# The last expert round also takes up to 32 further rows of its expert, by fp32 products from raw weights

### Which function is being tuned?

```python
D_MODEL, D_FF, N_EXPERTS, TOP_K = 1024, 2816, 8, 2
def swiglu(x, wg, wu, wd):
    return (jax.nn.silu(x @ wg) * (x @ wu)) @ wd

def moe(x, w_router_l, wg, wu, wd):
    logits = (x @ w_router_l).astype(jnp.float32)
    top_v, top_i = lax.top_k(logits, TOP_K)
    gates = jax.nn.softmax(top_v, axis=-1)
    combine = jnp.sum(jax.nn.one_hot(top_i, N_EXPERTS, dtype=jnp.float32) * gates[..., None], axis=-2)
    combine = combine.astype(x.dtype)
    out = jnp.zeros_like(x)
    for e in range(N_EXPERTS):
        out = out + combine[..., e:e + 1] * swiglu(x, wg[e], wu[e], wd[e])
    return out

# layer 0: recurrent/conv mixer, then a dense SwiGLU; layer 1: attention, then moe; both passes, then rmsnorm
```

### What was edited?

The list of rounds looks for an expert that has more than 128 and at most 160 rows (its number must be above 0). If there is one, its second chunk is dropped from the list and its first chunk is put last. In the last round TensorE also takes 32 rows that follow the first 128, with the tokens as a stationary operand of 32 columns: gate and up products of 128 weight columns each, written to four groups of 32 partitions, and down products of 512 columns. The first six units take the split weights in two passes, the others the raw fp32 weights in one, seven units ahead of the main products. ScalarE and VectorE make SiLU and the product for these rows too, and the final one-hot product gets one more product for each half of a token tile (six in all). Nothing of this is skipped where no expert qualifies; its one-hot columns then match no token.

```diff
+OVER = 32
+SPLIT_EXTRA = BLOCK
+EXTRA_AHEAD = BLOCK + 1
+EXTRA_SILU = {0: 0, 1: 1, **{GU_AT[j] + 3 - EXTRA_AHEAD: j for j in range(2, len(E_BLOCKS))}}
+EXTRA_TURN = {1: 1, **{u: j for u, j in EXTRA_SILU.items() if j >= 2}}
+EXTRA_COPY = {1: 0, **{u + 1: j for u, j in EXTRA_TURN.items()}}
+EXTRA_END = ROUND - EXTRA_AHEAD
+EXTRA_BANK = [6, 7, 6, 6, 6, 6]
+LAST_HOT = 32
...
+            ordered(pool.memset(extra_hot[:, :, :], 0.0))
+            for t in range(TILES):
+                dst, tmp_hot = (extra_hot[:, t, 0:5 * OVER], got[:, 0, 0:5 * OVER])
+                dst, tmp_hot = ([v[:, 2 * OVER * n:2 * OVER * n + OVER] for n in range(3)] for v in (dst, tmp_hot))
+                iota = k_sb[:, C_IOTA + P:C_IOTA + P + OVER]
+                for n in range(3):
+                    for k in range(2):
+                        ordered(pool.tensor_scalar((dst, tmp_hot)[k][n], iota, over_at[:, 3 * k + t:3 * k + t + 1],
+                                                   w12[:, k, t:t + 1], ALU.is_equal, ALU.mult))
+                    ordered(pool.tensor_tensor(dst[n], dst[n], tmp_hot[n], ALU.add))
             pool.sem_inc(last_hot_ok, 1)
+            row = pool.value_load(over[0:1, bass.ds(last + LIST_ROW, 1)], min_val=0, max_val=EXPERTS * P * TILES - P)
+            for n in range(4):
+                pool.dma_start(extra_rows[OVER * n:OVER * (n + 1), :],
+                               e_rows[bass.ds(row + P, OVER), 2 * P * n:2 * P * (n + 1)]).then_inc(extra_in, 16)
...
+            def extra_silu(j):
+
+                w = P if j < len(E_BLOCKS) - 1 else P // 2
+                act.wait_ge(extra_gu_ps, j + 1)
+                if j:
+                    act.wait_ge(extra_h_ps, j)
+                act.activation(extra_gu[0:w, :], ps[0:w, EXTRA_BANK[j], 0:P], ACT.Silu).then_inc(extra_silu_ok, 1)
...
+                    if is_last and u == 0:
+                        act.wait_ge(extra_ps, 1)
+                        act.activation(extra_x, ps[:, 6, 0:2 * P], ACT.Copy).then_inc(extra_x_ok, 1)
+                    if is_last and u in EXTRA_COPY:
+                        j = EXTRA_COPY[u]
+                        act.wait_ge(extra_h_ps, j + 1)
+                        act.activation(extra_h[j % 2], ps[:, EXTRA_BANK[j], 0:P], ACT.Copy).then_inc(extra_h_ok, 1)
+                    if is_last and u in EXTRA_SILU and u:
+                        extra_silu(EXTRA_SILU[u])
+                    if is_last and u == EXTRA_END:
+                        act.wait_ge(extra_down, 1)
+                        act.activation(extra_y, ps[:, 7, :], ACT.Copy).then_inc(extra_y_ok, 1)
+                    if is_last and u == LAST_HOT + 1:
+                        act.wait_ge(last_ps, 1)
+                        act.activation(last_turned, ps[:, 6, 0:TILES * P], ACT.Copy)
+                        act.activation(hot_turned(0), ps[:, 7, 0:TILES * P], ACT.Copy)
+                        act.activation(hot_turned(1), ps[:, 0, 0:TILES * P], ACT.Copy).then_inc(last_t_ok, 1)
+                        act.activation(small[0:1, 24:25], k_sb[0:1, 0:1], ACT.Sqrt)
...
+            pick, first_, second = chosen[:, 0:8], flag[:, 0:8], flag[:, 8:16]
+            for t in range(1, TILES):
+                ordered(dve.tensor_scalar(flag[:, 8 * t:8 * t + 8], cnt_f, P * t + 0.5, None, ALU.is_gt))
+            ordered(dve.scalar_tensor_tensor(out=pick, in0=cnt_f, scalar=P + OVER + 0.5, in1=second,
+                                             op0=ALU.is_lt, op1=ALU.mult))
+            ordered(dve.tensor_tensor(pick, pick, e_iota, ALU.mult))
+            ordered(dve.tensor_reduce(top_e, pick, AX_X, ALU.max))
+            ordered(dve.scalar_tensor_tensor(out=pick, in0=e_iota, scalar=top_e, in1=pick, op0=ALU.is_equal, op1=ALU.mult))
+            ordered(dve.tensor_scalar(first_, pick, 0.5, None, ALU.is_lt))
+            ordered(dve.tensor_tensor(second, second, first_, ALU.mult))
+            ordered(dve.tensor_scalar(has_over, top_e, 0.5, None, ALU.is_gt))
             ordered(dve.tensor_tensor_scan(upto, ones[:, 0:more], flag, 0.0, ALU.mult, ALU.add))
-            ordered(dve.scalar_tensor_tensor(out=place, in0=upto, scalar=float(EXPERTS), in1=flag,
-                                             op0=ALU.add, op1=ALU.mult))
-            ordered(dve.tensor_scalar(place, place, -1.0, None, ALU.add))
-            nth_round = k_sb[:, C_IOTA + EXPERTS:C_IOTA + ROUNDS_MAX]
+            n_extra = upto[:, more - 1:more]
...
+            ordered(dve.tensor_tensor(n_last, n_extra, has_over, ALU.add))
+            ordered(dve.tensor_tensor(place, upto, flag, ALU.mult))
+            ordered(dve.tensor_scalar(pick, pick, 0.5, n_last, ALU.is_gt, ALU.mult))
+            ordered(dve.tensor_tensor(place[:, 0:8], place[:, 0:8], pick, ALU.add))
+            nth_round = k_sb[:, C_IOTA + 1:C_IOTA + 1 + ROUNDS_MAX]
...
-            ordered(dve.tensor_scalar(over[0:1, LIST_N:LIST_N + 1], upto[0:1, more - 1:more], float(EXPERTS), None,
-                                      ALU.add))
-            ordered(dve.tensor_scalar(over[0:1, LIST_LAST:LIST_LAST + 1], upto[0:1, more - 1:more],
-                                      float(EXPERTS - 1), None, ALU.add))
...
+            ordered(dve.tensor_copy(over[0:1, LIST_N:LIST_N + 1], n_last[0:1, :]))
+            ordered(dve.tensor_scalar(over[0:1, LIST_LAST:LIST_LAST + 1], n_last[0:1, :], -1.0, None, ALU.add))
...
+                    if is_last and u in EXTRA_SILU:
+                        j = EXTRA_SILU[u]
+                        w = P if j < len(E_BLOCKS) - 1 else P // 2
+                        dve.wait_ge(extra_silu_ok, j + 1)
+                        dve.tensor_tensor(extra_gu[0:w, :], extra_gu[0:w, :], ps[0:w, EXTRA_BANK[j], P:2 * P],
+                                          ALU.mult).then_inc(extra_gu_ok, 1)
...
+                        if is_last and n + BLOCK < ROUND:
+                            dve.wait_ge(*extra_done(n + BLOCK))
...
+            def extra_product(c, weights, first_part, last_part):
+
+                kind, j, n = E_UNITS[c]
+                if kind == "down":
+                    wt = by_f(weights)
+                    nf = E_BLOCKS[j] // 256
+                    for ff in range(nf):
+                        f = n * nf + ff
+                        for hf in range(2):
+                            q = 2 * (f % 2) + hf
+                            ins = pe.matmul(ps[OVER * q:OVER * (q + 1), 7, :], extra_h[j % 2][:, OVER * f:OVER * (f + 1)],
+                                            wt[:, ff, hf * 512:(hf + 1) * 512], start=(j == 0 and f < 2),
+                                            stop=(j == len(E_BLOCKS) - 1))
+                    return ins
+                at_ = 0 if kind == "gate" else P
+                wt = by_k(weights)
+                for kk in range(4):
+                    ci = 4 * n + kk
+                    xt = extra_x[:, ci % 2 * P + ci // 2 * OVER:ci % 2 * P + ci // 2 * OVER + OVER]
+                    for q in range(E_BLOCKS[j] // P):
+                        ins = pe.matmul(ps[OVER * q:OVER * (q + 1), EXTRA_BANK[j], at_:at_ + P], xt, wt[:, kk, q * P:(q + 1) * P],
+                                        start=(ci == 0 and first_part), stop=(ci == KC - 1 and last_part))
+                return ins
+
+            def extra_unit(c, i):
+
+                kind, j, n = E_UNITS[c]
+                if c < SPLIT_EXTRA:
+                    pe.wait_ge(lo_ok, i * ROUND + (SPLIT_BASE + c + 1))
+                    extra_product(c, high_part(c).bitcast(F32), True, False)
+                    ins = extra_product(c, low_part(c).bitcast(F32), False, True)
+                else:
+                    at_, value = unit_full(c)
+                    pe.wait_ge(at_, i * (16 * SLOT_FILLS) + value)
+                    if kind == "down" and n == 0:
+                        pe.wait_ge(extra_h_ok, max(j + 1, 2))
+                    if kind == "gate" and n == 0 and j >= 2:
+                        pe.wait_ge(extra_h_ok, j)
+                    ins = extra_product(c, raw(c), True, True)
+                if c:
+                    ins.then_inc(extra_done(c)[0], 1)
+                return ins
+
+            def extra_turn(j):
+
+                w = P if j < len(E_BLOCKS) - 1 else P // 2
+                pe.wait_ge(extra_gu_ok, j + 1)
+                turn(ps[:, EXTRA_BANK[j], 0:w], extra_gu[0:w, :]).then_inc(extra_h_ps, 1)
+
             def one_round(i, is_last):
 
                 pe.wait_ge(xgt_d, i + 1)
+                if is_last:
+                    pe.wait_ge(extra_in, 16 * 4)
+                    for n in range(2):
+                        ins = turn(ps[:, 6, n * P:(n + 1) * P], extra_rows[:, n * P:(n + 1) * P])
+                    ins.then_inc(extra_ps, 1)
                 for u in range(ROUND):
                     kind, j, n = E_UNITS[u]
+                    if is_last and u == 1:
+                        extra_turn(0)
+                    if is_last and 3 <= u < EXTRA_END:
```

(101 more changed lines are left out.)

### Where does the old version spend its time?

The page is one execution under the profiler, slowest core; times in us unless marked ns, Lnnn a source line. Parts: engine busy times, 40 slices in busy tenths (PEclk is TensorE's granted clock), DMA queues, the critical chain, the costliest instruction groups (busy, mean ns, idle before and its releaser), DMA issues.

```text
span 1743.0 us, 21355 instructions
## 1 busy us (share of the span) xinstructions
PE 1649.4 (95%) x7958; PEld 1294.1 (74%) x7958; DVE 1083.8 (62%) x1010; ACT 907.8 (52%) x957; POOL 140.9 (8%) x96
## 2 busy tenths in 40 slices
PE   4999998999998799999799999999999999999996
PEld 2455536888887799784688888888888888888875
DVE  1424124343333442452787979898898979797997
ACT  2252114233232422320576868687777778686863
POOL 2000000200000000000150000000000000000275
PEclk8999998999999899999699999999999999999999
DMA  9979943683322720600798999999999999999992
GB/s 348 338 250 332 322 156 125 236 325 103 121 101 96 163 101 21 222 1 1 271 358 300 397 356 393 359 393 390 358 393 358 395 354 397 354 396 355 396 390 76
DMA packets 241711, 470.66 MB, mean 270 GB/s; under 512 B 29180, under 2 KB 72408, under 8 KB 241656
## 3 DMA queue, kind: packets, MB, share of 16 engines
q1 hardware_dynamic: 227808, 435.19, 69.2%
q0 software_dynamic: 7920, 28.41, 4.4%
q10 hardware_dynamic: 5928, 6.30, 1.2%
HBM read 446.76 MB, written 23.11 MB: 270 GB/s over the span
## 4 chain that ended last, share of the span: by engine, by line
PE 86%; DVE 6%; issue 3%; ACT 3%; DMA 1%; SPq 0%; DVEq 0%; ACTq 0%
PE ps L1950 28%; PE ps L1963 13%; PE ps L1740 11%; PE ps L1707 6%; PE ps L1757 5%; PE ps L1615 4%; PE ps L1796 4%; DVE e_lo L1459 4%; PE ps L1723 2%; PE ps L1897 2%; PE ps L1640 2%; PE ps L1834 2%; PE ps L1865 1%; PE ps L1816 1%; ACT e_hi L1070 1%
## 5 line engine op out<-in xcount | busy, mean ns | idle before, releaser
L1459 DVE TENSOR_TENSOR e_lo<-e_raw,e_hi 128x2048 fp32r<-128x2048 f32 (+1 forms) x324 | 690.4, 2161 | 95.3 <-ACT e_hi L1070 92.4
L1070 ACT ACTIVATE e_hi<-e_raw 128x2048 fp32r<-128x2048 f32 (+1 forms) x324 | 569.2, 1772 | 105.9 <-PE ps L1950 83.8
L1950 PE MATMUL ps<-e_hi,e_x 128*128 128x512 f32 (+1 forms) x1728 | 509.0, 374 | 2.6 <-DVE e_x L1524 2.6
L1950 PEld LDWEIGHTS ps<-e_hi,e_x 128*128 128x128 f32 x1728 | 315.8, 188 | 58.7 <-issue 2.8
L1950 PE MATMUL ps<-e_lo,e_x 128*128 128x512 f32 (+1 forms) x864 | 321.1, 372 | 0.0
L1963 PE MATMUL ps<-e_hi,e_h 128*128 128x512 f32 x792 | 223.5, 392 | 6.2 <-DVE e_h L1565 6.2
L1950 PEld LDWEIGHTS ps<-e_lo,e_x 128*128 128x128 f32 x864 | 162.9, 189 | 27.2
L1740 PE MATMUL ps<-split,hi_x 128*128 128x512 f32 (+1 forms) x576 | 171.7, 383 | 5.4 <-DVE lo_x L1330 5.4
L1963 PEld LDWEIGHTS ps<-e_hi,e_h 128*128 128x128 f32 x792 | 146.8, 188 | 38.7 <-DVE e_lo L1459 9.4
L1963 PE MATMUL ps<-e_lo,e_h 128*128 128x512 f32 x396 | 122.2, 390 | 0.0
L1740 PEld LDWEIGHTS ps<-split,hi_x 128*128 128x128 f32 x576 | 103.7, 190 | 24.8 <-issue 5.6
(11 more groups left out here) (279 smaller groups left out, 1825.7 us busy)
## 6 DMA issues: line engine op xcount, KB each, us to landing
e_raw<-in_moe_w_gate_dram SPq DMA_DIRECT2D x90, 1024.0 KB, 11.6
e_raw<-in_moe_w_up_dram SPq DMA_DIRECT2D x90, 1024.0 KB, 12.0
e_raw<-in_moe_w_down_dram SPq DMA_DIRECT2D x90, 1024.0 KB, 11.8
ring<-in_w_mod_dram SPq DMA_DIRECT2D x36, 1024.0 KB, 7.6
mod_extra<-in_w_mod_dram SPq DMA_DIRECT2D x12, 1024.0 KB, 7.3
e_rows<-route POOLq DMA_DIRECT2D x8, 1536.0 KB, 24.5
ring<-in_w_qkv_dram SPq DMA_DIRECT2D x6, 2048.0 KB, 8.8
ring<-in_w_in_dram SPq DMA_DIRECT2D x5, 2048.0 KB, 12.2
```

The lines of the kernel that those rows point to most:

```text
L1070: act.activation(high_part(c), raw(c), ACT.Copy).then_inc(hi_ok, 1)
L1459: dve.tensor_tensor(low_part(c), raw(c), high_part(c).bitcast(F32), ALU.subtract).then_inc(lo_ok, 1)
L1950: ins = pe.matmul(out, e_x[:, xt, ci, :], wt[:, kk, :], start=(ci == 0 and m == 0), stop=(ci == KC - 1 and m == 2))
```

### What were the times without the change?

| what | value |
|---|---|
| median of 3 runs | 1749.2 us (1746.12 to 1751.58) |
| profiled execution, its own time | 1744.54 us |
| its span in the trace | 1743.0 us |
| PE busy | 1649.4 us (95%) |
| VectorE (DVE) busy | 1083.8 us (62%) |
| ScalarE (ACT) busy | 907.8 us (52%) |
| granted TensorE clock, mean | 0.977 |
| expert gate/up products (L1950) on the chain that ended last | 28% |
| expert down products (L1963) on that chain | 13% |

### What happened to the run time?

Faster: a run takes 1.2% less time than it did.

The kernel takes 1727.3 us (median of 4 runs, 1725.9 to 1728.3) where the one before takes 1747.7 us (median of 4 runs, one more than in the table of the kernel before): ratio 0.9884, 95% interval 0.9867 to 0.99. That is 20.4 us less, a third of the 61 us that were forecast. The profiled execution's span went from 1743.0 to 1726.2 us, 16.8 us less.

The account below looks back on a forecast made before the run. TensorE was taken to set the time, with DMA at its limit too in looped rounds. Dropping one round gives -94.7 us; 22.4 + 6.6 + 7 - 3 us of work in the last adds 33: 1688 us, range 1669 to 1714.

Parts of the forecast that it names:

- The round that goes: Expert rounds before the last: if an expert qualifies, one looped round of nine goes, 94.7 us, all on the path.
- the products' price: Last round: 448 products of 128 columns at 50 ns, 22.4 us, and 44 of 512 at 151 ns, 6.6 us.
- the small terms: Transposes, six final products, longer list and small waits add some 7 us; last-round waits now covered give 3 back.
- the forecast's lowest price for 128 columns: Last round, gate and up: a quarter of 151 ns, 38 ns for each product; 50 ns was taken.
- That these products lie on the path: Last round: PE is busy for 93.3 of 96.9 us, so nearly all the added work lengthens the path.
- a longer list: List of rounds: its extra work, counted with transposes, six final products and small waits in some 7 us.
- TensorE's one wait there before the change: Last round: waits that PE's extra work now covers, giving 3 us back.
- the forecast's sentence on DMA's room: Last round: DMA has room, at 0.82, so the raw units should be there in time.
- the dearest case thought of for the products: Last round, gate and up: 130 ns for a 128-column product, from a transpose without overlap (8.3 / 64).

### Why the forecast had the direction right and the size wrong

The change drops one of nine expert rounds and takes the expert's further rows by fp32 products in the last round. The forecast was 94.7 us for the dropped round against 33 us of new work, 1688 us. Measured were 1727.3 us, ratio 0.9884.

**The round that goes: right.** Eight rounds run where there were nine (288 subtractions for the split weights, 36 for each round, where there were 324), and a looped round still takes 94.6 us.

**The main cause of the outcome: about 78 us of the 94.7 come back in the first and the last round, where 33 were forecast.** The last round grew from 96 to 152.6 us, 56.7 us; the first one grew by 15.9 us and started 4.0 us later, and the end took 1.4 us more. The 45 us between 33 and 78 have three parts of like size: the products' price (29 us forecast, 42.5 measured on TensorE), the first round itself (no term forecast, 15.9 measured), and the small terms (4 us net forecast, 19.6 measured: the later start, the end, and the 14.2 us by which the last round grew beyond the products).

**The term that was mis-sized: the price of the fp32 products, 29 us forecast, 42.5 measured on TensorE.** It was read as 43.6 us over 288 records, 151 ns for a product of 512 columns with a stationary of 32. But an fp32 product leaves two records in the trace. The program has 448 products of 128 columns in the last round and the trace 896 records of them (512 + 192 + 192), so a price per record is half a price per product. Counted so, the group of 288 records has 303 ns for each product, and 44 products make 13.3 us, not 6.6; 12.6 were measured as busy time. A quarter of it, the forecast's lowest price for 128 columns, becomes 76 ns and makes 34 us for 448 products; 31.8 were measured. A full-width fp32 product of 512 columns took 41.6 us / 48 = 867 ns, and an fp32r product 5.44 us / 24 = 227 ns:

```profile
892.83 5.44 PE ps L1963 x24
```

The Trainium skill, "FP8 and Floating Point Precision", TensorE Precision Notes, says that a true fp32 product makes four passes through the array; the trace agrees, 867 against 227 ns, 3.8 times.

**And the price isn't one per product, but one per set of products that go to different groups of 32 output partitions.** A down unit of four products, in four groups, takes 1.00 us; with three of the four left out, it still takes 0.98. So the last 28 units, of raw weights, cost some 1.0 us each, and the first eight, six of them in two passes, 14.6 us. The Trainium skill, "TensorE: Matmul & The Clock Gate", Part 3, has matmuls at different tile positions run concurrently in the array, and the down products here agree with it.

**That these products lie on the path: right, as far as the runs go.** With one product of 128 columns kept for each gate or up unit and pass (30 of 448) and one of 512 for each down unit (12 of 44), TensorE was busy with them for 22 us less, and the kernel took 1706.2 us, 21 us less.

**The step that was left out: GpSimd's place in the order.** The forecast had nothing on the first round but a longer list. There the one-hot columns for the further rows, 27 small ordered operations and 50 us, were put ahead of the request for the second round's rows. The request went out at 945.5 us, 45 us later than before, TensorE stood 10.5 us for it, and ran at a lower clock behind it: 48 products took 12.64 us there and 10.93 elsewhere. With the request moved ahead of these operations the kernel took 1713.8 us, ratio 0.982, which gives back 11 us; the first round fell from 110.8 to 97.6 us. The rest of the first round's loss is a lower clock in its first products (19.2 us for the first 72 in the run with the request moved, 16.6 before the change). TensorE had stood 5.7 us ahead of them, and 2.6 before the change. The round also starts 4.0 us later; 0.9 of it came from earlier work, and 3.1 from the longer list.

**The small terms in the last round: mis-sized too.** TensorE's one wait there before the change, 2.7 us, is gone, as the forecast had it (3 us), but 8.7 us of others have come: 4.3 us within two units of split weights, at places where the program has no wait, so that their cause stays open; 3.6 us ahead of transposes that wait for a product on VectorE; 0.8 us ahead of the first product for the further rows. The units of the expert's first 128 rows, where one lies between two units of the further rows, take 2.95 in place of 2.74 us, 5.5 us together, and transposes take 6.5 us of TensorE in place of 3.8. No wait for raw weights shows up by name, and DMA was at 0.57 there, so the forecast's sentence on DMA's room stands. With the transposes of the further hidden rows one unit later the 3.6 us vanish; the kernel took 1721.6 us, some 4 us less, which isn't clear of the noise. With both moves it took 1709.6 us, ratio 0.9789.

**What the sum can't do.** Left out altogether, the products for the further rows gave back 26 us (1699.0 us) and not their 42.5: TensorE then stood 17.7 us for the same transposes and ran at a granted clock of 0.90. Work on one engine and waits for another cover each other here; a term of such a sum is the time that the engine is occupied, not what its removal is worth. That last round still exceeds the old one by 27 us. By its trace some 15 of them are longer waits, and some 12 more busy time, most of it the gate and up products of the first 128 rows at the lower clock (the same 288 took 71.9 us, and 61.6 before the change); no run took the two apart.

**The range** (1669 to 1714) missed on the upper side: the dearest case thought of for the products was 130 ns for each one of 128 columns, but no case had any cost outside the last round beyond a longer list.

### What carries over to other kernels?

Before a price is read from a group of rows, count the operations of the program against its records: an fp32 product is two. And when work is added for the end of a kernel, look at where each engine's queue gets it: 27 small ordered operations on GpSimd, the least busy engine (8% of the span before the change), stood ahead of a load that the next round needed, and cost some 11 us, about half of the 20 us that the change won in the end; the cure was the order, with all the work kept.

A stretch of the chain that ended last that runs over another engine isn't idle time of the one that waits at its end; for that, read the idle time ahead of the instruction itself (1.06 us where the chain of the last round showed 5.0).

### What did the runs show of the hardware?

- An operation of GpSimd on 32 columns takes 0.47 us in one place and 4.59 us in another, where VectorE runs two subtractions from 896.4 to 901.0 us; it ends at 901.2, just behind them. The Trainium skill, "SBUF — State Buffer", Who interferes with whom, says that a VectorE instruction with two SBUF inputs contends with a GpSimd instruction that reads SBUF, and calls the shared port pair an exclusive lock; these rows agree. So 27 operations, which take 0.25 to 0.5 us each where no such subtraction runs beside them, lasted 50 us.
- After 10.5 us of waiting in the first round, TensorE's granted clock was 0.84 over the next 15 us, although it was busy throughout, so for a part of them it ran at the lower of its two levels (1.2 and 2.4 GHz); the window with the wait itself has 0.60.
- Products for two groups of 32 output partitions cost what products for four cost: the last block's gate and up units, with 8 products each, take 1.00 us as those with 16 do.
- An fp32 product leaves two records in the trace: 448 products in the program, 896 records.
